# Weight blocks held behind the layer norm's read, and a new order of loads and gates at the start

**Profile.** How to read it: one execution, slowest core, us unless ns; L and a number is a source line. 1 busy time by engine, 2 the same in 40 slices (tenths; PEclk the granted TensorE clock), 3 DMA queues, 4 the chain that set the end, 5 groups by cost and what they waited for, 6 DMA issues and landing times.

```text
span 2181.8 us, 29012 instructions; the slowest of 8 cores (2167.1 to 2181.8 us)
## 1 busy us (share of the span) xinstructions
PE 2039.2 (93%) x10048; PEld 961.2 (44%) x10048; DVE 1400.6 (64%) x1877; ACT 1078.6 (49%) x1326; POOL 202.4 (9%) x238
## 2 busy tenths in 40 slices
PE   5977999879999999999999979998999999999996
PEld 1453444534444444444434634454444444444442
DVE  4694347743698529975767725585349862798367
ACT  3644146631577328741546722565138741776145
POOL 2120000100000100010001100011000011001100
PEclk8998999989999999999999999999999999999998
DMA  9946263664553675477556465186264355546634
GB/s 151 170 136 113 39 97 41 163 106 62 76 77 52 90 110 78 52 95 147 83 78 114 113 116 83 20 155 141 53 97 78 52 80 82 80 67 88 97 56 154
DMA packets 217197, 204.22 MB, mean 94 GB/s; under 512 B 19799, under 2 KB 195543, under 8 KB 217054
## 3 DMA queue, kind: packets, MB, share of 16 engines
q0 software_dynamic: 179360, 155.05, 48.5%
q1 hardware_dynamic: 37694, 47.32, 7.3%
HBM read 316.97 MB, written 26.24 MB: 157 GB/s over the span
## 4 chain that ended last, share of the span: by engine, by line
PE 81%; DMA 7%; ACT 4%; DVE 4%; issue 3%; SPq 1%; DVEq 0%; ACTq 0%; POOL 0%; POOLq 0%
PE ps L310 81%; ACT arena L319 3%; DMA arena<-scr_n 2%; DVE arena L327 2%; DMA ws_sb<-w_in 1%; DMA arena<-scr_dg 1%; ACT L319 1%; DVE arena L323 1%; DMA x_sb<-xT 1%; DMA scr_n<-arena 1%; DVE S L323 1%; SPq L973 0%; DVE arena L704 0%; SPq L426 0%; DMA scr_u<-arena 0%
## 5 line engine op out<-in xcount | busy, mean ns | idle before, releaser
L310 PE MATMUL ps<-h_sb,ws_sb 128*128 128x512 bf16 x5376 | 1200.5, 382 | 22.4 <-DMA ws_sb<-w_in 7.8
L310 PEld LDWEIGHTS ps<-h_sb,ws_sb 128*128 128x128 bf16 x5376 | 526.4, 98 | 660.0 <-issue 45.1
L310 PE MATMUL ps<-arena,ws_sb 128*128 128x512 bf16 x2816 | 638.4, 382 | 50.8 <-DMA arena<-scr_n 48.0
L319 ACT ACTIVATE arena<-ps 128x1024 bf16<-128x1024 f32 (+4 forms) x493 | 401.4, 833 | 462.3 <-PE ps L310 455.7
L327 DVE SCALAR_TENSOR_TENSOR arena<-arena,cv_sb 128x1024 f32<-128x1024 bf16 x352 | 432.1, 1279 | 47.0 <-ACT arena L319 45.5
L310 PEld LDWEIGHTS ps<-arena,ws_sb 128*128 128x128 bf16 x2816 | 276.6, 98 | 388.2 <-issue 62.3
L319 ACT ACTIVATE arena<-ps,cv_sb 128x1024 f32<-128x1024 f32 (+2 forms) x272 | 263.9, 972 | 103.2 <-PE ps L310 66.7
L319 ACT ACTIVATE arena<-x_sb 128x1024 bf16<-128x1024 f32 (+1 forms) x128 | 116.1, 920 | 380.8 <-DVE x_sb L323 260.9
L323 DVE TENSOR_TENSOR arena<-arena 128x1024 bf16<-128x1024 f32 (+3 forms) x252 | 247.2, 1002 | 15.3 <-ACT arena L319 10.0
L327 DVE SCALAR_TENSOR_TENSOR arena<-arena,ps 128x1024 f32<-128x1024 f32 x66 | 80.5, 1220 | 236.5 <-PE ps L310 220.7
L319 ACT ACTIVATE arena<-arena 128x512 f32<-128x512 f32 (+3 forms) x257 | 201.6, 809 | 33.3 <-DVE arena L323 15.3
(11 more groups left out here) (59 smaller groups left out, 726.7 us busy)
## 6 DMA issues: line engine op xcount, KB each, us to landing
ws_sb<-w_up POOLq DMA_DIRECT2D x40, 1024.0 KB, 11.0
ws_sb<-w_in POOLq DMA_DIRECT2D x37, 1024.0 KB, 13.1
ws_sb<-w_down POOLq DMA_DIRECT2D x32, 704.0 KB, 9.3
arena<-scr_dg POOLq DMA_DIRECT2D x48, 288.0 KB, 4.4
scr_dg<-arena SPq DMA_DIRECT2D x32, 288.0 KB, 3.2
x_sb<-xT SPq DMA_DIRECT2D x32, 256.0 KB, 7.7
ws_sb<-w_out POOLq DMA_DIRECT2D x8, 1024.0 KB, 11.8
ws_sb<-w_ple_gate POOLq DMA_DIRECT2D x8, 1024.0 KB, 11.3
```

Source lines behind the costliest of these rows:

```text
L310: P.op("pe", lambda e: e.matmul(out_ap, l_ap, r_ap, start=start, stop=stop), reads=[l_t, r_t], writes=[out_t], inc=inc)
L319: P.op("act", lambda e: e.activation(out=out_ap, in_=in_ap, func=func, **kw), reads=[in_t] + list(rd), writes=[out_t])
```

**Starting point.**

| what | value |
|---|---|
| time, median of 3 (lowest, highest) | 2182.05 us (2176.74, 2217.2) |
| profiled execution: time, span of the slowest core | 2183.37 us, 2181.8 us |
| spans of the 8 cores | 2167.1 to 2181.8 us |
| mean granted TensorE clock of the cores | 0.975 to 0.978 |
| busy: PE, DVE, ACT, POOL | 2039.2 (93%), 1400.6 (64%), 1078.6 (49%), 202.4 us (9%) |
| chain that ended last: PE, DMA, ACT, DVE | 81%, 7%, 4%, 4% |
| GpSimd DMA queue (weights), share of the 16 engines' span | 48.5% |

**Task.**

```python
h = rmsnorm(x, g_mix[i])
zq, zf, zi, zog, zglu, zga, zgb = split(h @ w_in[i])          # 5120 columns
# branch A: gated linear recurrence, 4 heads of 128, chunks of 64
f = lb + (1 - lb) * sigmoid(zf); k = 1 - f; q = silu(zq)
o = recurrence(q, k, v=zi, log f)                             # S_t = diag(f_t) S_{t-1} + k_t v_t^T
y_a = (rmsnorm(o) * silu(zog)) @ w_br_a[i]
# branch B: GLU, causal depthwise convolution (31 taps), layer norm
u = (zglu[:512] + b) * sigmoid(zglu[512:] + b)
u = silu(layernorm(dwconv(u)))
y_b = u @ w_br_b[i]
x = x + (sigmoid(zga) * y_a + sigmoid(zgb) * y_b) @ w_out[i]
# gated MLP with a 3-tap convolution, then the per-layer embedding
up = dwconv3(rmsnorm(x) @ w_up[i]);  x = x + (silu(up[:2816]) * up[2816:]) @ w_down[i]
x = x + sigmoid(rmsnorm(x) @ w_ple_gate[i]) * (p[i] @ w_ple_proj[i])
```

**Change tried.** Five things are done. In the mixer, the release of `glua` (which issues the block five places on) moves behind a wait of the GpSimd queue for the landing of `ucs`, and `br1` goes ahead of `gb1` in the ring. In the first pass, heads 0 and 1's weights are loaded ahead of x's second rows, the value block is first in the ring and `smask` is made by memsets; its gates run heads 0 and 1 over the first row, then over the second, then head 2, the values, head 3. In the other passes, the first eight gate products run in another order and the pending finish of the last norm sits behind two of them instead of four. `ple` and `ple_last` take PSUM banks in another order.

```diff
...
 
-        def plan_pass(l, stages):
+        def plan_pass(l, stages, vfirst):
             W = {}
             if "mix" in stages:
-                for nm, b in (("f", 1), ("q", 0), ("v", 2), ("og", 3), ("glub", 5), ("glua", 4)):
+                order = (("f", 1), ("q", 0), ("v", 2), ("og", 3), ("glub", 5), ("glua", 4))
+                if vfirst:
+                    order = (order[2],) + order[:2] + order[3:]
+                for nm, b in order:
                     W[nm] = wadd([blk_k(w_in, l, 8, b * 512, 512)])
-                for ob in range(2):
-                    W["ga%d" % ob] = wadd([blk_k(w_in, l, 8, 3072 + ob * 512, 512)])
-                    W["gb%d" % ob] = wadd([blk_k(w_in, l, 8, 4096 + ob * 512, 512)])
-                    W["br%d" % ob] = wadd(blk_br(l, ob * 512))
+                W["ga0"] = wadd([blk_k(w_in, l, 8, 3072, 512)])
+                W["gb0"] = wadd([blk_k(w_in, l, 8, 4096, 512)])
+                W["br0"] = wadd(blk_br(l, 0))
+                W["ga1"] = wadd([blk_k(w_in, l, 8, 3584, 512)])
+                W["br1"] = wadd(blk_br(l, 512))
+                W["gb1"] = wadd([blk_k(w_in, l, 8, 4608, 512)])
                 for ob in range(2):
...
                 for hf in range(NHALF):
-                    plans[(l, stage, hf)] = plan_pass(l, [stage])
+                    plans[(l, stage, hf)] = plan_pass(l, [stage], l == 0 and hf == 0)
 
...
         pcs = {}
-        sidx = {"f": 0, "q": 1, "v": 2, "og": 3}
+        sidx = {"v": 0, "f": 1, "q": 2, "og": 3}
 
...
         P._wait("pool", landed(xt[3][0][0]))
-        for nm in ("f", "q", "og"):
-            load_piece(nm, 0)
-        P._wait("sp", landed(pcs["q", 0]))
-        load_x(0, 1)
-        P.dma("sp", lambda e: e.dma_start(out=smask.ap, in_=const_d[:, 256:768]), out_t=smask)
-        P._wait("pool", landed(xt[4][0][1]))
-        for nm in ("f", "q", "og"):
-            load_piece(nm, 1)
-        load_piece("v", 0)
-        P.dma("pool", lambda e: e.dma_start(out=ident.ap, in_=const_d[:, 0:128]), out_t=ident)
-        for hd in (2, 3):
+        for hd in range(2):
             for nm in ("f", "q", "og"):
                 load_piece(nm, hd)
+        P._wait("sp", landed(pcs["q", 1]))
+        load_x(0, 1)
+        P._wait("pool", landed(xt[3][0][1]))
+        for nm in ("f", "q", "og"):
+            load_piece(nm, 2)
+        P.dma("pool", lambda e: e.dma_start(out=ident.ap, in_=const_d[:, 0:128]), out_t=ident)
+        load_piece("v", 0)
+        for nm in ("f", "q", "og"):
+            load_piece(nm, 3)
         P.dma("sp", lambda e: e.dma_start(out=mask.ap, in_=const_d[:, 128:256]), out_t=mask)
...
         wstate["emitted"] = 4
+        mset(smask, smask.ap, 1.0)
+        mset(smask, smask.ap[:, 0::128], 0.0)
         mset(ones, ones.ap, 1.0)
...
 
+            first = [{}, {}]
             if not early:
-                first = [gate_mm(0, 0, nm) for nm in ("f", "q", "v", "og")]
-                flush()
+                for hd, nm in ((0, "f"), (0, "q"), (0, None), (0, "v"), (1, "f"), (1, "q"), (1, "v"), (0, "og"), (1, "og")):
+                    if nm is None:
+                        flush()
+                    else:
+                        first[hd][nm] = gate_mm(hd, 0, nm)
             sog = [AR(c * 1024, 1024, BF16, "sog%d" % c) for c in range(8)]
...
                 mset(S32, S32.ap, 0.0)
+            def tset(hd, t_):
+                return tmp[t_ if early and hd >= 2 else hd % 2]
+
+            def gate_og(hd, t_, pz):
+                cs = slice(t_ * 4, (t_ + 1) * 4)
+                act(Bank(None, sog[cs]), sogv[:, cs, hd, :], pz, pz.ap.rearrange("p (c t) -> p c t", c=4), AF.Silu)
+
             def gate_ev(hd, t_, pf, pq, pv, pz):
                 lb_a, oml_a, lb_t = lb_ap(l, hd)
-                A, G, B, C, Fq = tmp[t_ if early else hd % 2]
-                cs = slice(t_ * 4, (t_ + 1) * 4)
+                A, G, B, C, Fq = tset(hd, t_)
                 j = t_ * 4 + hd
...
                 act(Fq, Fq.ap, pq, pq.ap, AF.Silu)
-                act(Bank(None, sog[cs]), sogv[:, cs, hd, :], pz, pz.ap.rearrange("p (c t) -> p c t", c=4), AF.Silu)
+                if pz is not None:
+                    gate_og(hd, t_, pz)
                 ts(A, A.ap, A, A.ap, oml_a, lb_a, ALU.mult, ALU.add, rd=[lb_t])
...
             def gate_ph2(hd, t_):
-                A, G, B, C, Fq = tmp[t_ if early else hd % 2]
+                A, G, B, C, Fq = tset(hd, t_)
                 cs = slice(t_ * 4, (t_ + 1) * 4)
...
                         pt[u, nm] = gate_mm(u[0], u[1], nm) if nm in names else None
-                    wrel(W[nm])
+                    if nm in names:
+                        wrel(W[nm])
                     if nm == "f" and not early:
...
 
+            def unit(hd, t_):
+                gate_ev(hd, t_, gate_mm(hd, t_, "f"), gate_mm(hd, t_, "q"), None, gate_mm(hd, t_, "og"))
+
             if early:
-                for hd in range(3):
-                    for t_ in range(2):
-                        gate_ev(hd, t_, gate_mm(hd, t_, "f"), gate_mm(hd, t_, "q"), None, gate_mm(hd, t_, "og"))
-                        if hd == 0 and t_ == 0:
-                            start_norm(1)
-                    both((hd, 0), (hd, 1))
-                    if hd == 1:
-                        for j in range(8):
-                            pv = gate_mm(j % 4, j // 4, "v")
-                            cp(Vtok[j], Vtok[j].ap, pv, pv.ap)
+                unit(0, 0)
+                unit(1, 0)
+                start_norm(1)
+                both((0, 0), (1, 0))
+                unit(0, 1)
+                unit(1, 1)
+                both((0, 1), (1, 1))
+                unit(2, 0)
+                unit(2, 1)
+                both((2, 0), (2, 1))
+                for j in range(8):
+                    pv = gate_mm(j % 4, j // 4, "v")
+                    cp(Vtok[j], Vtok[j].ap, pv, pv.ap)
+                wrel(W["v"])
                 closing((3, 0), (3, 1), ("f", "q", "og"))
...
                             closing((2, 1), (3, 1), ("f", "q", "v", "og"))
+                            continue
+                        if t_ == 0 and hp_ == 0:
+                            for hd in hds:
+                                gate_ev(hd, 0, *[first[hd][nm] for nm in ("f", "q", "v")], None)
+                            for hd in hds:
+                                gate_og(hd, 0, first[hd]["og"])
                         else:
                             for hd in hds:
-                                gate_ev(hd, t_, *(first if (hd, t_) == (0, 0) else [gate_mm(hd, t_, nm) for nm in ("f", "q", "v", "og")]))
-                            both((hds[0], t_), (hds[1], t_))
+                                gate_ev(hd, t_, *[gate_mm(hd, t_, nm) for nm in ("f", "q", "v", "og")])
+                        both((hds[0], t_), (hds[1], t_))
 
...
                 wrel(W["glub"])
-                wrel(W["glua"])
                 mt, vt = AR(65792, 1024, F32, "mt"), AR(66816, 1024, F32, "vt")
...
             to_channels()
+            P._wait("pool", landed(ucs))
+            wrel(W["glua"])
             branch_a(0, 2)
...
             wrel(W["ga1"])
+            wrel(W["br1"])
             wrel(W["gb1"])
-            wrel(W["br1"])
             npair = 2 if l == 0 and hf == 0 else 3
...
         def ple(l, hf, W, h, pbt, pbv):
-            set_banks((), (0, 1, 2))
+            set_banks((), (0, 1, 2) if hf == 0 else (1, 2, 0))
 
...
         def ple_last(l, W, h, pbt, pbv):
-            set_banks(range(6), ())
+            set_banks((2, 3, 4, 5, 0, 1), ())
             wgs = [wtile(W["pg%d" % i]) for i in range(2)]
...
```

**Forecast.** TensorE is busy for 93% of the span, so time can only come out of its waits, low-clock stretches and the ends. 28 - 4 + 5 + 4 + 3 = 36 us off 2182 gives 2146 us, range 2127 to 2166.

**After the run.** Run time went down by 1.5%.

The changed kernel takes 2145.25 us (median of four, 2141.82 to 2150.29) against 2179.39 us for the kernel before: a ratio of 0.9854 with a 95% interval of 0.9817 to 0.9892. That is about 32 us off 2180, clear of the noise and short of 2%. Medians are of all executions of a kernel; the ratios leave out those in which the cores of a die ran longer at a lower granted clock, as happens now and then whatever the kernel.

A forecast was written before the change was run, and what follows sets the result against it.

The forecast's parts named there:

- The read, 28 us predicted: Four mixer passes: read of the norm's result lands in 6 us, each TensorE wait falls from 12 to about 5 us.
- 4 us taken back for the held blocks: Mixer passes: two held weight blocks have some 21 us before they are needed, about their transfer time; 4 us lost.
- 5 us for the second head: Start: the second head's matmuls fill part of TensorE's first gap, though x's second rows come later; 5 us gained.
- 4 us for the stall: Start: the value block's slot is free earlier, so TensorE's 4.2 us stall for the GLU block goes; 4 us gained.
- 3 us for the gate order and the banks: Gates' new order in the passes other than the first, and the PSUM bank orders: 3 us gained together.

**Why the prediction was right, and which of its terms were not.**

The prediction was 36 us off, to 2146 us; about 32 to 34 us came off. The main cause was named and is shown: a weight block read from DRAM on the GpSimd queue ran beside the read of the layer norm's result on the SyncE queue, and TensorE stood waiting for that read. With the hold of the weight blocks alone, and nothing else of the change but the order of two blocks, the kernel took 2151.0 us, a ratio of 0.9855 to the kernel before. With all of the change but the hold it took 2174.76 us, a ratio of 0.9966. In both the read's landing went with the hold: 5.7 us with it and 11.3 us without it.

**The read, 28 us predicted.** The estimate was that half the bytes in the same stretch lands in about half the time, 6 us instead of 11.5, so that each wait falls from 12 to 5 us. It landed in 4.5 us, TensorE's wait for it fell from a median of 42.5 us to 9.6 us over the cores, and the stretches from the read's issue to the end of branch B's first units fell from 130.0 to 98.7 us in sum, 31.3 us. The mechanism was right and the size a little small. The clock is part of what comes back, which the prediction had no term for: on one core, in one pass, with the blocks not held, the granted clock was 0.66 over a 15 us stretch with the wait and 0.90 over the 18 us behind it; with the blocks held it was 1.00 in both. Over all of the profiled execution the mean granted clock of the cores was 0.975 to 0.978 before and 0.985 to 0.988 with the hold alone. That one block beside the read does it was seen by holding just that block and letting the other go 20 us early: the read still landed in 4.6 us, and the kernel took 2145.5 us.

The Trainium skill, "DMA: Bandwidth & Descriptors", section "Issuing engines are not separate DMA queues", says that DMAs started by the sync and the gpsimd engine run on the same 16 DMA engines and interleave. The traces agree: the SyncE queue's read took 11.3 us beside a block of the GpSimd queue and 4.5 us without it, and the DMA engines' busy share was 1.01 over the wait for the slower one.

**4 us taken back for the held blocks: nothing was.** The prediction feared that two blocks issued only after the read would land late. TensorE's waits for weight blocks are 0.6 us on the slowest core of the changed kernel, and none lies behind a norm's read in its pass. The blocks were issued at 461.63 and 463.12 us, and TensorE first used them at 481.98 and 483.71 us, over 20 us later.

**The start, 5 us for the second head and 4 us for the stall: this is the step that failed.** The second head's weights, loaded ahead of x's second rows, were to fill a gap of TensorE (5 us), and a slot freed earlier was to end the 4.2 us stall for the GLU block (4 us). Both things happened as described: twice as many matmuls ran before x's second rows, and the stall fell from 4.20 to 0.30 us. The first transposes of the recurrence came 5.0 us earlier in the median of the cores, 103.6 instead of 108.7 us. But the kernel with the hold alone, which has the old start, reached them at 104.5 us, so most of that is not shown to come from the new start. And what was gained there was lost again: TensorE then waited 3.79 us for ScalarE's copy of the transposed keys, where the wait was 1.08 us before, and its next eight matmuls took 3.62 us instead of 1.89, with a granted clock of 0.59 over 109.8 to 116.0 us. The old start makes the same exchange. Before, the six cores that stalled 4.2 to 5.3 us for the GLU block waited 1.08 us for ScalarE, and the two that stalled 0.4 us or not at all waited 3.85 us. From the first transposes to the norm's read of the first pass the two kernels with the old start took 91.4 and 91.8 us, and the four with the new start 93.8 to 94.9 us. By that read only 2.5 us are left between the changed kernel and the kernel before, and even those are not safe: the kernel with the hold alone got there at 195.8 us, and the four kernels with the new start at 196.7 to 198.9 us. So of 9 us predicted nothing can be shown to remain. The prediction took a wait of TensorE away and counted it in full, without asking what the engines behind it needed by then.

**3 us for the gate order and the banks: too little.** The bank order of the embedding stage took 3.0 us out of the layer boundary on every core, and 1 to 3 us at the end. The gate order gave more at one place and nothing elsewhere. Before, the output gate's block of layer 1, issued at 1110.08 us, was used by the fourth product of the pass, and TensorE waited 3.62 us for it on core 5; now it is the seventh. With the new gate order and the old banks the boundary takes 124.4 us on every core, and with the old gates 125.0 to 130.2 us over two kernels' cores: 1.5 to 2.3 us by the medians. In the second halves' passes the stretches that hold the gates, from the issue of a `w_out` block to the next recurrence, did not move (127.1 and 126.9 us, 118.4 and 118.4 us).

So the total was near because a term that came to nothing (9 us) stood against three that came out better: 3 us on the read, 4 us not taken back, and some 3 to 5 us on banks and gate order. That these cancelled is luck. The times split in the same way: the median span of the eight cores, as a median of the executions that the ratios use, was 2171.0 us before, 2141.4 us with the hold alone and 2135.8 us with the whole change. So the hold gave about 30 us where 24 were predicted, and all the rest about 6 us where 12 were.

**What to carry to other kernels.**

When the critical engine waits for a small transfer, look at what else is issued within the microseconds before it, on every queue: holding the weight blocks until a 1 MB read had landed took 31 us out of four passes here (27 us with only the block beside the read held), because the blocks were needed some 20 us later and the read at once. A prefetch issued as early as its buffer allows is not free if it meets the one transfer that is waited for. And before a wait that is removed is counted as gain, follow the chain to the next engine: at the start here a stall of 4.2 us went, and the wait for ScalarE behind it grew from 1.08 to 3.79 us.

**What was not expected of the hardware.**

In the changed kernel's profiled execution, cores 0 and 1 were the slowest, and not by their waits for the read (8.9 and 9.6 us; median 9.6). In the four MLP stretches core 0's TensorE was busy throughout, and yet they took longer there than on core 5. Windows of core 0, and then of core 5, as above:

```profile
743.00:977.00 234.00, 234.00 (x1074) 105.50 (x1073) 165.37 (x185) 126.54 (x122) 20.96 (x23) 0.99 0.66 89
1777.00:2012.00 235.00, 235.00 (x1071) 105.60 (x1070) 157.07 (x178) 126.55 (x122) 20.35 (x23) 0.98 0.61 81
```

```profile
740.00:971.00 231.00, 231.00 (x1072) 104.70 (x1070) 165.23 (x184) 126.59 (x122) 20.47 (x22) 1.00 0.63 90
1768.00:1999.00 231.00, 231.00 (x1072) 104.67 (x1070) 157.34 (x178) 126.57 (x122) 20.53 (x22) 1.00 0.56 83
```

The granted clock of core 0 is 0.98 to 0.99 over stretches in which it never idled; core 5 had 1.00. The four stretches came to 931.1 us on core 0 and 920.2 us on core 5, 10.9 us in a stage that the change leaves as it was. The loss comes in short pieces. In this one core 0, first below, was granted 0.81 and core 5 1.00, both busy throughout; core 1 had 0.81 too, and cores 2 to 7 had 1.00:

```profile
1851.50:1857.00 5.50, 5.50 (x23) 2.27 (x22) 5.46 (x8) 4.29 (x5) 0.00 (x0) 0.81 1.16 173
1851.50:1857.00 5.50, 5.50 (x27) 2.45 (x25) 5.46 (x7) 4.40 (x6) 0.00 (x0) 1.00 0.00 0
```

No core of the other five profiled executions shows that level. What lowers the clock of some cores there is left open; it is the reason why the medians of the cores, and not the slowest core, are compared above. It also hides part of the gain between the two profiled executions: the median span of the cores fell from 2174.9 to 2135.4 us.
